# Two buffers instead of four for the attention weights of the next head

## The diff under test

`wraw` has two slots instead of four; pieces 0 and 2 share slot 0, pieces 1 and 3 share slot 1. The transfers of pieces 2 and 3 are issued after VectorE has split pieces 0 and 1 (`w_lo`), and in the loop over heads they come behind the stores of k and v and the load of `kc`, and ahead of the two loads of `wmA`. The semaphores of arrival are two instead of four, with matching counts. The steps in which ScalarE and VectorE do their splits are as before.

```diff
-                wraw, off = sb("wraw", [P, 4, 2, 3 * VD], off)
+                wraw, off = sb("wraw", [P, 2, 2, 3 * VD], off)
...
-                w_in = [sem(st, f"at_w_in{i}") for i in range(4)]
+                w_in = [sem(st, f"at_w_in{i}") for i in range(2)]
...
                         for j in range(2):
-                            sp.dma_start(wraw[:, i, j].rearrange("p (i n) -> p i n", i=3),
-                                         w[:, 2 * i + j, :, bass.ds(h * VD, VD)]).then_inc(w_in[i], 16)
+                            sp.dma_start(wraw[:, i % 2, j].rearrange("p (i n) -> p i n", i=3),
+                                         w[:, 2 * i + j, :, bass.ds(h * VD, VD)]).then_inc(w_in[i % 2], 16)
...
-                    for i in range(4):
+                    load_w(0, 0)
+                    load_w(0, 1)
+                    for i in (2, 3):
+                        sp.wait_ge(S["w_lo"], i - 1)
                         load_w(0, i)
...
                     with sp.Fori(0, H - 1) as h:
                         sp.wait_ge(S["w_lo"], 4 * h + 4)
-                        for i in range(4):
-                            load_w(h + 1, i)
+                        load_w(h + 1, 0)
+                        load_w(h + 1, 1)
                         store_kv(h)
                         sp.wait_ge(S["rot_T"], NR * h + 1)
                         load_kc(h + 1)
+                        for i in (2, 3):
+                            sp.wait_ge(S["w_lo"], 4 * h + 3 + i)
+                            load_w(h + 1, i)
                         sp.wait_ge(S["wmA_used"], DC * h + DC)
                         load_wmA(h + 1, 0)
                         load_wmA(h + 1, 1)
...
-                        act.wait_ge(w_in[i], 32 * h + 64)
-                        nc.scalar.activation(whh[:, 2 * i:2 * i + 2], wraw[:, i], ACT.Copy).then_inc(S["w_hi"], 1)
+                        act.wait_ge(w_in[i % 2], 64 * h + 96 + 32 * (i // 2))
+                        nc.scalar.activation(whh[:, 2 * i:2 * i + 2], wraw[:, i % 2], ACT.Copy).then_inc(S["w_hi"], 1)
...
                         dve.wait_ge(S["w_hi"], 4 * h + 5 + i)
-                        nc.vector.tensor_tensor(whl[:, 2 * i:2 * i + 2], wraw[:, i], whh[:, 2 * i:2 * i + 2].bitcast(F32),
+                        nc.vector.tensor_tensor(whl[:, 2 * i:2 * i + 2], wraw[:, i % 2], whh[:, 2 * i:2 * i + 2].bitcast(F32),
                                                 ALU.subtract).then_inc(S["w_lo"], 1)
```

More of the change, by code:

```diff
@@ L738, in _ @@
                     for i in range(4):
-                        act.wait_ge(w_in[i], 32)
-                        nc.scalar.activation(whh[:, 2 * i:2 * i + 2], wraw[:, i], ACT.Copy).then_inc(S["w_hi"], 1)
+                        act.wait_ge(w_in[i % 2], 32 * (i // 2) + 32)
+                        nc.scalar.activation(whh[:, 2 * i:2 * i + 2], wraw[:, i % 2], ACT.Copy).then_inc(S["w_hi"], 1)
                     act.sem_inc(S["o_evac"], 1)
```

## The computation

```python
def project_qkv(h, w):
    b, n, _ = h.shape
    q, k, v = jnp.split(h @ w, 3, axis=-1)
    ...

def diff_attention(q, k, v, lam):
    ...
        s = jnp.einsum('bqhcd,bkhcd->bhcqk', qi, k).astype(jnp.float32)
        p = jax.nn.softmax(s, axis=-1)
        a = p[:, :, 0] - lam * p[:, :, 1]
        return jnp.einsum('bhqk,bkhe->bqhe', a.astype(v.dtype), v)
    ...
            qs, ks_, vs = project_qkv(hs, attn_wqkv[a])
            qs = apply_axial_rope(qs, cos, sin)
            ks_ = apply_axial_rope(ks_, cos, sin)
            ...
            ms = attn_output(diff_attention(qs, k_all, v_all, lam), subln_g[a], attn_wo[a], lam_init)
```

## Baseline

| | |
|---|---|
| median of three runs | 3638.0 us |
| the profiled execution: time, span | 3638.7 us, 3636.9 us |
| PE busy | 3263.7 us (90%) |
| DVE busy | 1733.5 us (48%) |
| ACT busy | 779.4 us (21%) |
| PE, DVE, ACT busy between 140 and 180 us, in the softmax part of head 0 | 37.76, 28.59, 29.65 us of 40 |

### One profiled run, no edit

One profiled execution on the slowest core, in us unless ns is written; L12 is line 12 of the kernel. 1 busy time (PEld: TensorE's weight loads), 2 busy tenths in 40 slices (PEclk: granted clock), 3 DMA queues, 4 the chain that ended last, 5 costly groups with the idle time before them and its releaser, 6 DMA issues. The chain is left out here.

```text
span 3636.9 us, 61365 instructions
## 1 busy us (share of the span) xinstructions
PE 3263.7 (90%) x24360; PEld 3114.3 (86%) x24360; DVE 1733.5 (48%) x3016; ACT 779.4 (21%) x1798; POOL 325.8 (9%) x426
## 2 busy tenths in 40 slices
PE   5999999997957999999999997266999999999995
PEld 2888888896747999999999996155999999999995
DVE  4666666666564444345344443875233233233232
ACT  3555555554210100100100112120100100100111
POOL 2000000000100100000010011520010010010011
PEclk8999999998878999999999998587999999999997
DMA  5111111102337888788788782066688688688683
GB/s 194 33 50 50 50 50 50 50 25 84 129 137 279 284 303 295 256 305 300 250 305 300 269 285 65 31 246 221 227 293 287 227 293 287 226 293 288 231 280 116
DMA packets 416849, 722.28 MB, mean 199 GB/s; under 512 B 15969, under 2 KB 336130, under 8 KB 416802
## 3 DMA queue, kind: packets, MB, share of 16 engines
q1 hardware_dynamic: 396194, 669.12, 52.7%
q0 software_dynamic: 11616, 38.94, 4.2%
q10 hardware_dynamic: 8992, 13.63, 1.4%
HBM read 673.40 MB, written 48.23 MB: 198 GB/s over the span
## 5 line engine op out<-in xcount | busy, mean ns | idle before, releaser
L1449 PE MATMUL bank<-ex_xT,ring 128*128 128x144 f32 x11264 | 1388.3, 286 | 5.7 <-DVE ex_xT L1527 5.7
L1449 PEld LDWEIGHTS bank<-ex_xT,ring 128*128 128x128 f32 x11264 | 1384.6, 190 | 6.5 <-issue 5.9
L1466 PE MATMUL bank<-ex_hid,ring 128*128 128x144 f32 x5632 | 702.4, 287 | 0.0
L1466 PEld LDWEIGHTS bank<-ex_hid,ring 128*128 128x128 f32 x5632 | 692.5, 190 | 0.9
L1491 ACT ACTIVATE ex_ge<-bank 128x432 f32<-128x432 f32 (+1 forms) x128 | 64.1, 501 | 1304.8 <-PE bank L1449 1304.8
L1554 DVE RECIPROCAL ex_t<-ex_t 128x432 f32<-128x432 f32 (+1 forms) x128 | 336.4, 2628 | 4.4
L1574 DVE TENSOR_SCALAR ex_yeC<-bank,valC 16x512 f32<-16x512 f32 x64 | 44.7, 734 | 584.2 <-PE bank L1481 584.2
L1553 DVE TENSOR_SCALAR ex_t<-ex_ge 128x432 f32<-128x432 f32 (+1 forms) x128 | 46.9, 366 | 562.2 <-ACT ex_ge L1491 562.2
L1499 ACT ACTIVATE ex_yT<-bank,modc 128x128 f32<-128x128 f32 x256 | 95.4, 373 | 788.8 <-PE bank L1466 788.8
L550 PE MATMUL bank<-whh,hTh 128*128 128x384 f32 x576 | 201.0, 349 | 15.3 <-DVE whl L856 15.3
L837 DVE TENSOR_REDUCE nm<-bank 128x1 f32<-128x1152 f32 x144 | 176.5, 1235 | 76.8 <-PE bank L598 76.8
(11 more groups left out here) (223 smaller groups left out, 3242.8 us busy)
## 6 DMA issues: line engine op xcount, KB each, us to landing
ring<-in_expert_w_gate SPq DMA_DIRECT2D x96, 1536.0 KB, 8.8
ring<-in_expert_w_up SPq DMA_DIRECT2D x96, 1536.0 KB, 12.4
ring<-in_expert_w_down SPq DMA_DIRECT2D x96, 1536.0 KB, 12.2
ring<-in_expert_w_gate SPq DMA_DIRECT2D x32, 1024.0 KB, 6.2
ring<-in_expert_w_up SPq DMA_DIRECT2D x32, 1024.0 KB, 8.7
ring<-in_expert_w_down SPq DMA_DIRECT2D x32, 1024.0 KB, 18.4
ex_wm<-in_w_mod SPq DMA_DIRECT2D x16, 1536.0 KB, 10.5
wraw<-in_attn_wqkv SPq DMA_DIRECT2D x64, 192.0 KB, 3.2
```

What stands on the lines that cost most here:

```text
L1449: last = nc.tensor.matmul(bank[:, banks[j % 2], f * CAP:(f + 1) * CAP], wv[:, c, f * P:(f + 1) * P], xT[:, c], start=(c == 0), stop=(c == ...
L1466: last = nc.tensor.matmul(bank[:, YB[m // 3], (m % 3) * CAP:(m % 3 + 1) * CAP], wv[:, q, m * P:(m + 1) * P], hid[:, f], start=(f == 0), st ...
```

## Timing with the edit

New time over old: 1.0231, so slower.

The changed kernel takes 3722.6 us (median of four runs, 3715.47 to 3729.5) against 3638.35 us for the kernel before (median of four runs): a ratio of 1.0231 (95% interval 1.0212 to 1.0251), or 84 us more. The profiled execution took 3726.0 us, its span is 3724.2 us.

The account below looks back on a forecast made before the run. No engine has much slack in the softmax, where in-order ScalarE would wait for late weight pieces: 66 us over seven heads, 3 for the start, 2 for the clock, sum 71 us; likeliest 3709 us, range 3692 to 3732.

Parts of the forecast that it names:

- the first wait: Softmax of each head with a next one: ScalarE's copy of piece 2 waits, so the exp behind it starts some 5.3 us late.
- the second wait: One softmax step later: ScalarE's copy of piece 3 meets the same wait, about 4.5 us.
- VectorE catches up in the first gap: During the first stall VectorE catches up and splits piece 1 almost 1 us earlier in relation to ScalarE.
- a falling clock: TensorE's clock may fall in a gap of about 5 us: 2 us added for the whole kernel, as an estimate.
- The idle time that was to absorb part: Present idle time in the softmax of each head takes some 0.4 us off each of the two waits.
- The transfers: Weight pieces 2 and 3: two transfers issued about 0.72 us apart, the second landing 2.7 to 3.2 us after its issue.
- The start: Head 0 also waits for pieces 2 and 3: last split near 87.7 us instead of 84.39, costing 3 us.

## Review

### Why the prediction was right, and which of its terms were off

**Main cause.** Pieces 2 and 3 of the next head's weights are requested only after VectorE has split pieces 0 and 1, which is later than ScalarE wants to copy them. ScalarE takes its instructions in order, so its exps stand behind the copies. Over seven heads it waits 62.7 us for these transfers, where it waited for none before, and TensorE, whose clock falls in the gaps, is slower for some microseconds after each. With two buffers and the late requests kept, but ScalarE's copies of pieces 2 and 3 put two steps later (and VectorE's splits of them one step later), the kernel took 3638.18 us, 1.0002 of the time before; with four separate buffers but the late requests it took 3723.42 us, as much as the change (3722.6 us). So the time of the request relative to the copy is the cause, and not the sharing of buffers, the addresses, or transfers beside the softmax. A head loses 12.0 us. In the two heads in which filler work on TensorE kept the clock up it lost 10.0 us, so some 10 of the 12 us are the late transfers by themselves and some 2 are the slow clock.

**The waits.** The prediction built the first wait from VectorE's split, two issues and the landing, 5.3 us; measured were 5.4 to 5.5 us. For the second it said 4.5 us; measured were 3.0 to 4.3 us, 3.5 in the mean. The two together are 9.0 us per head (62.7 / 7). The prediction took 0.4 us of idle time off each of 5.3 and 4.5 us and wrote 9.4 us; its own terms give 9.0 us, or 63 us for seven heads, so this sum had an arithmetic slip of 3 us. That its terms also come to the measured 9.0 us is chance: the second wait was 1.0 us shorter than it said, and the measured waits have no idle time taken off them.

**Why the second wait is shorter.** The reason given, that VectorE catches up in the first gap and asks for piece 3 almost 1 us earlier relative to ScalarE, explains only a small part. With filler work that keeps TensorE's clock up, that wait was 5.04 and 5.22 us in two heads, 0.3 to 0.5 us below the first. In the change it was 3.00 us in head 0, because ScalarE came to its copy late: it had first waited 1.54 and 1.32 us for transposes at the slow clock. With piece 3 alone requested late, its wait was 5.5 us.

**The clock, the term that was mis-sized.** The prediction gave 2 us in all to a falling clock, with no row behind the figure. In the first gap TensorE stands idle for 5.57 us; after it the granted clock is 0.50 (1.2 GHz) for about 5 us, and six score matmuls take 2.29 us instead of 1.32. The cost per head is 12.0 us where the waits are 9.0 us; 3.0 us per head, 21 us in all, are there beside them. ScalarE's wait for TensorE's transposes, which rose from 41 to 68 us, is where most of it shows. With filler transposes in the gaps the kernel took 3709.66 us, 14 us less than with the same late requests and no filler, although ScalarE waited 4.8 us more for transfers. The two intervals (1.0172 to 1.0216 and 1.0218 to 1.0252) just miss each other, and leave some 10 us to either side of the 14.

The heads of that run's trace say it more closely. Two of them kept the full clock and lost 9.9 and 10.1 us instead of 12.0: 2.0 us per head, 14 us in seven, is what the slow clock costs in the change by these two, seven times the 2 us of the prediction. In the other five the clock fell once, after the first gap; they lost 10.0 to 10.9 us, hardly more, as their second wait was shorter. In the change it falls after both gaps in every head. Read this way, the fall that has another wait behind it is mostly hidden in that wait, and the last fall is the one that is paid; no run varied this alone. With piece 3 alone requested late there is one gap with no wait behind it, and a head lost 2.2 us beside its wait of 5.5 us. The Trainium skill ("TensorE: Matmul & The Clock Gate", HAM oscillation — how this bites in real kernels) describes a kernel whose matmuls wait for a transfer in every round and start each round at the slow clock. This trace agrees, though TensorE waits here by way of ScalarE: 0.50 after a gap of 5.57 us.

**The idle time that was to absorb part.** The prediction took 0.8 us per head off for it. In the change it can't be seen under the slow clock. In the two heads with filler that kept the full clock the waits are 10.55 and 10.73 us and the heads lose 9.9 and 10.1 us: 0.6 us is absorbed, close to what was said.

**The transfers.** In the changed kernel they land 2.6 us after their issue at the least and 2.9 us in the median (6.7 at most), at the lower end of the 2.7 to 3.2 us that were assumed. The Trainium skill ("DMA: Bandwidth & Descriptors", Anatomy of one DMA — SWDGE (gpsimd) path) gives about 2.0 us fixed and 436 GB/s behind it; for 192 KB that is an estimate of 2.45 us. It is a fit for transfers that GpSimd issues, and these are issued by SyncE; the measured 2.6 us at least are a little above it.

**The start.** Head 0 was to lose 3 us, as pieces 2 and 3 wait for the splits of 0 and 1. In the trace of the change the last split ahead of head 0 is 3.0 us later and the first copy in head 0 2.5 us later, with the offset of 1.1 us at the beginning of the attention taken off; with the later copies that copy is 2.1 us later. In the time it can't be told: the interval of the run with later copies is 0.9993 to 1.0012, some 3.5 us to either side.

**The sum.** Forecast were 66 us for the waits, 3 for the start and 2 for the clock, 71 us; the median rose by 84 us, and the two traced runs differ by 87 us: about 70 for the waits at full clock (7 x 10.0), 14 for the clock, 2.5 for the start and 1 that was there ahead of the attention. The time of 3722.6 us lies inside the range of 3692 to 3732, 13 us above the likeliest, mostly by a clock term that was too small by 12 us.

### What to carry to other kernels

Before a buffer is shared, find for the second user both times in the trace: when the buffer comes free plus issue and landing, and when the consumer wants the data; here, from the trace of the kernel before, they were about 157.1 and 151.8 us, and the consumer stood in front of the exps of an in-order engine. Memory could be saved at no measured cost, not by taking the change back but by moving the copies two steps later, behind the landing (3638.18 us). Where the gap reaches TensorE, price the matmuls after it at the slow clock too, here some 2 us for the last gap of a head; what an earlier gap costs this way comes mostly off the next wait.

### What was not expected of the hardware

The loss is uneven: by the last evacuation of each head, the heads of the kernel before take 98.0 to 98.1 us, and in the change one of the same work takes 11.5 us more and another 13.2 us. The long one is the head with the longest second wait, 4.28 us. And a gap of some 2 us was followed by the slow clock in one head and not in another: with filler transposes ahead of the gap, head 2 had a granted clock of 0.66 in the mean from 379 to 384 us, behind 2.06 us of idle time, while head 0 kept 1.00 behind 2.31 us and, behind its second filler, 2.92 us. In the change without filler a gap of 2.84 us was followed by the slow clock. What decides between the two isn't shown by these runs.
